# Double norms of 512 tokens, computed by halves of 256 tokens

### What does this kernel compute?

```python
def rmsnorm(x, g):
    y = x * lax.rsqrt(jnp.mean(x * x, axis=-1, keepdims=True) + EPS)
    return y * g

for l in range(2):                                   # first block
    h = rmsnorm(x, g_pre_mix[l])                     # ... h @ w_in, attention, pool, sgu, conv branches
    x = x + rmsnorm(merged @ w_out[l], g_post_mix[l])            # post_mix, then
    h = rmsnorm(x, g_pre_ffn[l])                                 # pre_ffn
    f = (silu(h @ w_ffn_gate[l]) * (h @ w_ffn_up[l])) @ w_ffn_down[l]
    x = x + rmsnorm(f, g_post_ffn[l])                            # post_ffn, then pre_mix of
                                                                 # the next layer, or a_norm of the second block
```

### Which lines change?

The last unit of output of each double norm is computed for tokens 0 to 255 and then for tokens 256 to 511, with the column sums of the first half placed between products of the second half. The sums, the root, the inverse and the row are made for each half separately. The first four tiles of the next three units are done for half 0, then for half 1, on TensorE, ScalarE and VectorE; tiles four to seven are done whole. The products on constants are gone. At the double norm that ends in `pre_mix1`, the loads of the second layer's tables are issued between the halves and the whole tiles. The core of the diff (the new semaphores and `cols2(c)`, which gives the 256 columns of half `c`, are left out):

```diff
+            def norm_halves(p, name, then, between):
+                pb = NORMS[then][2]
+                for c in range(2):
+                    for k in range(4):
+                        if c:
+                            act.wait_ge(x_done, XDONE[name] + k + 1)
+                        else:
+                            act.wait_ge(half_x, 4 * p + k + 1)
+                        nc.scalar.activation(H_hi[:, k, cols2(c)], X[:, k, cols2(c)], ACT.Copy, scale=v(then, k)).then_inc(hi_ready if c else half_hi, 1)
+                        if k >= 2:
+                            act.wait_ge(sq_summed, 11 * p + 4 * c + k - 1)
+                        nc.scalar.activation(SQ[:, k % 2, cols2(c)], X[:, k, cols2(c)], ACT.Square).then_inc(sqp_ready if c else half_sqp, 1)
+                        if c == 0 and k == 0:
+                            act.wait_ge(ssum_ready, NORMS[name][0] + 1)
+                            nc.scalar.activation(st[:, 1, 10:12], ps[:, 6, 0:2], ACT.Sqrt, bias=v("eps"), scale=1.0 / D).then_inc(std_ready, 1)
+                between()
+                for k in range(4, DT):
+                    norm_tile(then, lambda k: X[:, k, :], (x_done, XDONE[name]), k, True, H_dst)
+                norm_root(then, D)
...
+                    def tables_and_tick():
+                        act.wait_ge(w_used, U["win"])
+                        act.wait_ge(lo_ready, SPLIT[f"conv{l - 1}"] + 2)
+                        layer_tables()
+                        tick(U["win"] + 1)
+                    norm_halves(2 * l - 1, f"post_ffn{l - 1}", f"pre_mix{l}", tables_and_tick)
...
+                def last_tile(p, name, srcs, readies):
+                    n, b, pb, t, on_pe = NORMS[name]
+                    s = (b + DT - 1) % 2
                     nc.scalar.activation(hn[:, 0, 0:1], ones[:, 0:1], ACT.Sqrt)
-                    norm_root(name, D, by_token=True)
+                    act.wait_ge(sq_added, b + DT - 2)
+                    act.wait_ge(*readies[0])
+                    nc.scalar.activation(SQ[:, s, cols2(0)], srcs[0], ACT.Square).then_inc(half_sq, 1)
+                    act.wait_ge(half_sum, p + 1)
+                    nc.scalar.activation(st[:, 1, 8:10], ps[:, 7, 0:2], ACT.Sqrt, bias=v("eps"), scale=1.0 / D).then_inc(half_std, 1)
+                    tick(U["ffn"] if p % 2 == 0 else (l + 1) * U_LAYER)
+                    act.wait_ge(*readies[1])
+                    nc.scalar.activation(SQ[:, s, cols2(1)], srcs[1], ACT.Square).then_inc(sq_ready, 1)
...
+            def together_halves(p, u0, split):
+                pb = NORMS[split][2]
+                def product(u, k, c=None):
+                    s, cs = u % WSLOTS, slice(0, S) if c is None else cols2(c)
+                    return three(ps[:, s, cs], w_hi[:, s, k * P:(k + 1) * P], w_lo[:, s, k * P:(k + 1) * P], H_hi[:, k, cs], H_lo[:, k, cs], k == 0 and c == 0, k == DT - 1)
+                def squares(k):
+                    pe.wait_ge(sqp_ready, pb + k + 1)
+                    MM(ps[:, 7, :], ones[:], SQ[:, k % 2, :], start=False, stop=k == DT - 1).then_inc(sq_summed if k < DT - 1 else ssum_ready, 1)
+                pe.wait_ge(w_lo_ready, u0 + 2)
+                pe.wait_ge(unit_out, u0 - 1)
+                pe.wait_ge(half_std, p + 1)
+                for c in range(2):
+                    for k in range(4):
+                        if c:
+                            pe.wait_ge(lo_ready, SPLIT[split] + k + 1)
+                        else:
+                            pe.wait_ge(half_lo, 4 * p + k + 1)
+                        for u in range(u0, u0 + 3):
+                            if c == 0 and k == 0 and u == u0 + 2:
+                                pe.wait_ge(w_lo_half, u + 1)
+                            product(u, k, c)
+                        if c:
+                            pe.wait_ge(sqp_ready, pb + k + 1)
+                        else:
+                            pe.wait_ge(half_sqp, 4 * p + k + 1)
+                        MM(ps[:, 7, cols2(c)], ones[:], SQ[:, k % 2, cols2(c)], start=k == 0 and c == 0, stop=False).then_inc(sq_summed, 1)
+                        if c == 0 and k == 1:
+                            inverse_row(p, 1)
+                pe.wait_ge(w_lo_ready, u0 + 3)
+                pe.wait_ge(lo_ready, SPLIT[split] + 5)
+                for u in range(u0, u0 + 3):
+                    product(u, 4)
+                squares(4)
+                for u in range(u0, u0 + 3):
+                    for k in range(5, DT):
+                        if u == u0:
+                            pe.wait_ge(lo_ready, SPLIT[split] + k + 1)
+                        m = product(u, k)
+                        if u == u0:
+                            squares(k)
+                    m.then_inc(w_used, 1)
+            def inverse_row(p, c):
+                pe.wait_ge(post_inv, 2 * p + c + 1)
+                for j in range(2):
+                    m = MM(ps[:, 4 + 2 * c, j * P:(j + 1) * P], st[:, 0, 8 + 2 * c + j:9 + 2 * c + j].to_broadcast([P, P]), ident[:], start=True, stop=True)
+                m.then_inc(post_turned, 1)
+            def last_unit(p, name, u, xh, xl, tiles, at):
+                n, b, pb, t, on_pe = NORMS[name]
+                pe.wait_ge(w_lo_ready, u + 1)
+                pe.wait_ge(unit_out, u - 3)
+                s = u % WSLOTS
+                for c in range(2):
+                    for k in range(tiles):
+                        if c and k == at:
+                            pe.wait_ge(half_acc, p + 1)
+                            pe.wait_ge(std_ready, n)
+                            for j in range(2):
+                                m = MM(ps[:, 7, j:j + 1], ACC[:, j * P:(j + 1) * P], ones[:, 0:1], start=True, stop=True)
+                            m.then_inc(half_sum, 1)
+                        m = three(ps[:, 6 if c else s, cols2(c)], w_hi[:, s, k * P:(k + 1) * P], w_lo[:, s, k * P:(k + 1) * P],
+                                  xh(k)[:, cols2(c)], xl(k)[:, cols2(c)], k == 0, k == tiles - 1)
+                    m.then_inc(w_used if c else half_mm, 1)
+                inverse_row(p, 0)
+                pe.wait_ge(sq_added, b + t)
+                for j in range(2):
+                    m = MM(ps[:, 6, j:j + 1], ACC[:, (2 + j) * P:(3 + j) * P], ones[:, 0:1], start=True, stop=True)
+                m.then_inc(ssum_ready, 1)
...
-            def keep_awake(n):
-
-                for _ in range(n):
-                    MM(ps[:, 5, 0:2 * P], ones[:], CS[:, 0:2 * P], start=True, stop=True)
-
-            def post_norm(p, name):
-
-                n, b, pb, t, on_pe = NORMS[name]
-                keep_awake(2 if name.startswith("post_mix") else 5)
-                pe.wait_ge(sq_added, b + t)
-                pe.wait_ge(std_ready, n)
-                for j in range(4):
-                    m = MM(ps[:, 7, j:j + 1], ACC[:, j * P:(j + 1) * P], ones[:, 0:1], start=True, stop=True)
-                m.then_inc(ssum_ready, 1)
-                keep_awake(2)
-                pe.wait_ge(post_inv, p + 1)
-                for j in range(4):
-                    m = MM(ps[:, 6, j * P:(j + 1) * P], st[:, 0, 8 + j:9 + j].to_broadcast([P, P]), ident[:], start=True, stop=True)
-                m.then_inc(post_turned, 1)
-                keep_awake(6)
...
-                gemm(uo + 1, U_OUT - 1, Mh, Ml)
-                post_norm(2 * l, f"post_mix{l}")
-                together(U["ffn"], 3, Hh, Hl, SPLIT[f"pre_ffn{l}"], square_sum(f"pre_ffn{l}"))
-
-                def ffn(size, u0, i, e, first=0):
+                gemm(uo + 1, U_OUT - 2, Mh, Ml)
+                last_unit(2 * l, f"post_mix{l}", uo + U_OUT - 1, Mh, Ml, DT, 4)
+                together_halves(2 * l, U["ffn"], f"pre_ffn{l}")
...
+                ffn(6, U["ffn"] + 48, None, SPLIT[f"ffn{l}"] + 16, downs=DT - 1)
+                last_unit(2 * l + 1, f"post_ffn{l}", U["ffn"] + U_FFN - 1, Yh, Yl, 6, 5)
+            together_halves(2 * L1 - 1, B2, "a_norm")
...
-            def post_norm(p, name, then, split):
-
-                dve.wait_ge(std_ready, NORMS[name][0] + 1)
-                VE.reciprocal(st[:, 0, 8:12], st[:, 1, 8:12]).then_inc(post_inv, 1)
-                dve.wait_ge(post_inv, p + 1)
-                dve.wait_ge(post_turned, p + 1)
-                def part(k):
-                    link(VE.scalar_tensor_tensor(XS[:, k % 2, :], Dn[:, k, :], v(name, k), ps[:, 6, :], ALU.mult, ALU.mult))
-                part(0)
-                for k in range(DT):
+            def post_norm(p, name, then, u, added):
+                n, b, pb, t, on_pe = NORMS[name]
+                s, d = (b + DT - 1) % 2, DT - 1
+                def last_half(c, bank_):
+                    src, dst = ps[:, bank_, cols2(c)], Dn[:, d, cols2(c)]
+                    return VE.tensor_tensor(dst, dst, src, ALU.add) if added else VE.tensor_copy(dst, src)
+                def add_half(c):
+                    return VE.tensor_tensor(ACC[:, cols2(c)], ACC[:, cols2(c)], SQ[:, s, cols2(c)], ALU.add)
```

(119 more changed lines are left out.)

### What did one profiled run look like?

The page is one execution under the profiler, slowest core; times in us unless marked ns, Lnnn a source line. Parts: engine busy times, 40 slices in busy tenths (PEclk is TensorE's granted clock), DMA queues, the critical chain, the costliest instruction groups (busy, mean ns, idle before and its releaser), DMA issues. The chain is left out here.

```text
span 2772.3 us, 34707 instructions
## 1 busy us (share of the span) xinstructions
PE 2735.8 (99%) x12570; PEld 2221.9 (80%) x12570; DVE 1227.2 (44%) x1607; ACT 1064.2 (38%) x1567; POOL 1273.7 (46%) x984
## 2 busy tenths in 40 slices
PE   9999999999999999999999999999999998999999
PEld 7777877888877788787888877888888876788887
DVE  6755556212247654555121258743224237443222
ACT  4344434222343444434222248433324338533222
POOL 5455443444454544553444445454444432354443
PEclk9999999999999999999999999999999999999999
DMA  4333232333333333332333322333333220233333
GB/s 143 96 102 99 91 92 75 99 98 93 98 100 92 98 97 97 99 92 74 99 99 95 96 92 91 94 97 99 93 97 129 79 82 16 63 98 94 96 98 98
DMA packets 72700, 259.17 MB, mean 93 GB/s; under 512 B 8193, under 2 KB 9089, under 8 KB 72449
## 3 DMA queue, kind: packets, MB, share of 16 engines
q1 hardware_dynamic: 71280, 254.17, 30.4%
q10 hardware_dynamic: 1296, 3.28, 0.3%
HBM read 255.31 MB, written 2.10 MB: 93 GB/s over the span
## 5 line engine op out<-in xcount | busy, mean ns | idle before, releaser
L363 POOL TENSOR_TENSOR w_lo<-w_raw,w_hi 128x512 fp32r<-128x512 f32 x476 | 629.7, 1323 | 1411.4 <-ACT w_hi L389 1410.4
L855 PE MATMUL ps<-H_hi,w_hi 128*128 128x512 f32 x2240 | 898.1, 401 | 12.8 <-DVE H_lo L1395 7.4
L857 PE MATMUL ps<-H_hi,w_lo 128*128 128x512 f32 x2240 | 872.8, 390 | 0.0
L856 PE MATMUL ps<-H_lo,w_hi 128*128 128x512 f32 x2240 | 872.4, 389 | 0.0
L389 ACT ACTIVATE w_hi<-w_raw 128x1024 fp32r<-128x1024 f32 x476 | 499.8, 1055 | 562.9 <-DMA w_raw<-w_all 562.6
L365 POOL TENSOR_TENSOR w_lo<-w_raw,w_hi 128x512 fp32r<-128x512 f32 x476 | 650.8, 1367 | 0.0
L855 PEld LDWEIGHTS ps<-H_hi,w_hi 128*128 128x128 f32 x2240 | 420.5, 188 | 120.5 <-issue 26.4
L856 PEld LDWEIGHTS ps<-H_lo,w_hi 128*128 128x128 f32 x2240 | 420.6, 188 | 96.5 <-issue 12.2
L857 PEld LDWEIGHTS ps<-H_hi,w_lo 128*128 128x128 f32 x2240 | 420.4, 188 | 88.6
L855 PE MATMUL ps<-Y_hi,w_hi 128*128 128x512 f32 x1168 | 457.2, 391 | 5.9 <-DVE Y_lo L1887 2.1
L857 PE MATMUL ps<-Y_hi,w_lo 128*128 128x512 f32 x1168 | 454.7, 389 | 0.0
(11 more groups left out here) (271 smaller groups left out, 2484.9 us busy)
## 6 DMA issues: line engine op xcount, KB each, us to landing
w_raw<-w_all SPq DMA_DIRECT2D x476, 512.0 KB, 3.5
X<-xT SPq DMA_DIRECT2D x8, 256.0 KB, 5.4
rel_bias<-bias ACTq DMA_DIRECT2D x1, 2048.0 KB, 9.5
outT<-X SPq DMA_DIRECT2D x8, 256.0 KB, 3.1
sguw<-sgu_wT ACTq DMA_DIRECT2D x2, 256.0 KB, 3.1
CS<-cossin SPq DMA_DIRECT2D x1, 256.0 KB, 7.7
sgub<-sgu_b ACTq DMA_DIRECT2D x2, 128.0 KB, 3.1
sgug<-sgu_g ACTq DMA_DIRECT2D x2, 128.0 KB, 3.2
```

What stands on the lines that cost most here:

```text
L363: nc.gpsimd.tensor_tensor(w_lo[:, s, 0:UNIT // 2], w_raw[:, s, 0:UNIT // 2], f(w_hi[:, s, 0:UNIT // 2]), ALU.subtract).then_inc(w_lo_half, 1)
L855: MM(out, wh, xh, start=start, stop=False)
L856: MM(out, wh, xl, start=False, stop=False)
L857: return MM(out, wl, xh, start=False, stop=stop)
```

### How long did it take before?

| what | value |
|---|---|
| median of three runs | 2774.6 us |
| profiled execution, its own time | 2774.31 us |
| span of the profile | 2772.3 us |
| TensorE busy | 2735.8 us (99%) |
| VectorE, ScalarE, GpSimd busy | 1227.2, 1064.2, 1273.7 us |
| granted TensorE clock over the span | 0.999 |
| products on constants (line 937), 92 records | 22.2 us busy |
| weight load of a 128x128 block, mean | 0.188 us |
| products of squares with ones (line 920), 64 records of 128x512 | 32.7 us busy |
| TensorE waiting for `H_lo` | 7.4 us in 5 waits, 1.7 us the longest |

### Faster or slower?

Run time stayed within half a per cent, up by 0.48%.

The changed kernel takes 2788.87 us (median of five runs, 2787.93 to 2790.03) against 2774.6 us: ratio 1.0048, 95% interval 1.0037 to 1.0059. It is slower by 14.3 us; 2763 us was forecast. The profiled execution took 2790.03 us, span 2788.3 us; TensorE is busy 98% of it, and the mean granted clock fell from 0.999 to 0.993.

The account below looks back on a forecast made before the run. TensorE was taken to set the time. Each of four double norms saves 6 us and gives part back, net about 3 each, 12 in all (10.5 to 12 with the table-load delay): 2763 us, range 2755 to 2769.

Parts of the forecast that it names:

- the gain of 12 us: Over four double norms: about 3 us net each, 12 us in all, 10.5 to 12 with the table-load delay.
- Removing the constants alone gives nothing: TensorE's stretch without products in a double norm: constants fill part of it, the serial chain ends it; removal alone gives nothing.
- 6 us saved in each stretch without products: Between last output product and first on H: 8.8 or 9.65 us become about 3, or 3.5 behind six blocks.
- Half 0's chain runs under the products of half 1: Last output unit: half 0's chain is hidden by half 1's products, about 2.9 us; second sums and row cost about 1.
- A half tile takes 1.4 to 1.5 us on VectorE: Tiles on H: three half pieces take about 1.4 to 1.5 us, TensorE's half tile the same, so VectorE's lead goes.
- Tiles 4 to 7 wait 1.3 us; the table loads cost 1.5 us more once: Whole tiles wait about 1.3 us; before pre_mix1, ScalarE's table loads delay tile 4 by some 1.5 us more.
- The named way to the slow side: 256-column products held at 0.188 us, not 0.12: 456 cost 32 us more, about 2796 us; slower by over 0.2% 0.05.

### Why was the prediction wrong?

The forecast was 2763 us, faster by 12; measured were 2788.9 us, slower by 14.3. The kernel got slower through two costs that the prediction did not count, and taking them away shows both. The first is TensorE's clock, which falls to 1.2 GHz behind waits that no longer hold products on constants: with constants put back into these waits the changed kernel took 2780.9 us, 8.0 us less. The second is VectorE, which runs beside GpSimd's subtractions of weights and is slowed by them: with the subtractions for the two units concerned left out, and the small rest of these weights with them, it took 2778.7 us, 10.1 us less. With both taken away it took 2773.8 us (ratio to before 0.9996, 0.9986 to 1.0005), 15.1 us less; 3 us are in both, since without the subtractions the waits are shorter and the clock held in two of the four double norms. The other 11 us of the miss are the gain of 12 us itself: even without both costs the halves gain nothing that can be measured, since the last unit and the tiles behind it give back what the shorter wait saves.

- **Removing the constants alone gives nothing.** This is the step that failed first: the prediction took the constants for mere filling of TensorE's wait and put their absence at nothing. Taken out of the kernel before, with all else as it was, they cost 8.3 us (2782.9 us, ratio 1.0032, 1.002 to 1.0044): the first product on H started when it had, but its successors ran 0.43 us apart in place of 0.23, at a granted clock of 0.51 to 0.56. The changed kernel waits less, but its wait holds nothing: 2.63 to 3.0 us idle, only four records of one-column sums behind it, and then, in the first double norm, 5.5 us at a granted clock of 0.53, in which narrow products start 0.21 us apart in place of 0.12. The profile of before could not show a fall that the constants prevented. The Trainium skill, "TensorE: Matmul & The Clock Gate", Part 1, says that the array's clock is gated to 1.2 GHz when the engine is idle and to 2.4 GHz when it is busy. The windows here agree: 0.53 behind the empty wait, 1.00 in the same tiles behind a wait filled with constants.

- **6 us saved in each stretch without products.** The mechanism was right, the size off: 4.5 us (8.83 to 4.36, 9.66 to 5.16). VectorE's half pieces were put at 0.42 to 0.48 us, and they take that when alone. But the first add to X took 1.48 us in the first double norm, where GpSimd's subtraction of weights began 0.07 us ahead of it. Without that subtraction the piece took 0.42 us and the stretch 3.31 us. The piece with one operand in PSUM took 0.48 us beside GpSimd and without it. The Trainium skill, "SBUF — State Buffer", "Who interferes with whom", says that a VectorE instruction with two SBUF inputs contends with a GpSimd instruction that reads SBUF, and that one with at most one such input, outside the two-port modes, does not. These two pieces agree. The sign was in the profile before: its first add took 1.62 us against 0.69 us for the next four, and with the subtractions left out there the stretch was 7.91 us and the kernel 3.1 us faster. So this collision is not new. The prediction took the stretch before with it and priced the stretch after without it; like for like, without subtractions in either kernel, the halves save 4.6 us (7.91 to 3.31).

- **Half 0's chain runs under the products of half 1.** This held for a last unit of eight blocks (0.75 us longer, where about 1 us was allowed). It failed for six: half 1 lasts only 2.2 us there, and VectorE reached half 0 2.5 us after its last product had started, since two adds of earlier squares took 3.49 us beside GpSimd; before, they took 1.43 us at this place, with GpSimd idle. TensorE waited 1.9 us for the sums. The unit grew from 4.08 to 6.94 us; without GpSimd's subtractions it took 4.94 us. Twice 2.0 us is the larger part of the 4 to 7 us that the collisions cost more than in the kernel before.

- **A half tile takes 1.4 to 1.5 us on VectorE.** It takes 1.59 us, and busy time is not what sets it. Leaving out one of the three VectorE pieces left the period at 1.59 us: it is the round trip of add, `H_hi` on ScalarE and `H_lo`, one tile after the other. A whole tile takes 2.33 us in the same order, so half the columns cost 0.68 of the time. On VectorE four tiles become 8 x 1.59 = 12.7 us in place of 9.3 us. Before, TensorE was the slower one (2.93 us a tile) and VectorE ran ahead of it; now VectorE has no lead left. At the full clock tiles 0 to 3 took 14.03 us against 11.40, where the sum had allowed about 1 us. A run that changes the order of these pieces was not made, so what another order would give is open.

- **Tiles 4 to 7 wait 1.3 us; the table loads cost 1.5 us more once.** Right in size: behind the first product of tile 4 the stretch grew by 1.5 us (12.14 to 13.64 with both costs taken away), and the table loads cost 1.2 us once (15.20 against 14.03 us in tiles 0 to 3 of the second double norm, with constants in).

- **The named way to the slow side** was a 256-column product held by its weight load, 0.19 us each. That did not happen: these products start 0.12 us apart at the full clock. The kernel was slower by other ways, which the prediction did not name.

Added up for one double norm of eight blocks without both costs, against the kernel before: 5.5 us won in the stretch without products, 0.9 of them by the missing collision; 0.75 us given back in the last unit, 2.6 us in tiles 0 to 3, 1.5 us behind them; 0.6 us remain, where 3 were forecast. Against the kernel before with the same subtractions left out (2771.6 us) nothing remains: this norm takes 37.17 us against 36.94. Outside the double norms the profiles show other short falls of the clock; 1.7 us of the 16 us between the two profiled spans lie in one at about 141 us, a place that the change doesn't touch.

### What carries over to other kernels?

Before products on constants are removed, ask what the clock does in the wait that they fill, and run the old kernel without them: it is a deletion of three calls, and it prices the removal. When a chain is cut in halves, price each half by the round trip between the engines, not by half of its columns, and look at what GpSimd does beside each VectorE piece with two SBUF operands. A first instance that is much longer than its like (1.62 against 0.69 us) can be such a collision, as it was here; find out before its column count is halved. And when an experiment takes a cost out of the changed kernel, take it out of the old one too, or the gain that is left holds some of it.

### What did the runs show of the hardware?

- Products of 256 float32r columns, each with its own weight load, start 0.12 us apart at 2.4 GHz and 0.21 us apart at 1.2 GHz; the weight load is recorded with 0.19 us and 0.33 us.
- A single idle wait of 2.63 us, with small products on both sides, went ahead of a fall to 1.2 GHz in the changed kernel, while the kernel before kept 2.4 GHz through an idle wait of 1.67 us behind products on constants. With GpSimd's subtractions left out of the changed kernel, the clock held past an idle wait of 1.58 us in two double norms and fell past one of 1.56 us in the other two.
- A VectorE add of 256 columns with two SBUF operands took 1.48 us beside a GpSimd subtraction that had begun 0.07 us ahead of it, and 0.42 us without it; a piece of the same width with a PSUM operand took 0.48 us in both cases.
